# Expert output in four blocks of 32 partitions, scattered to the residual by four row tiles at once

## What was changed

The expert's output is copied by one ScalarE instruction in the layout in which it leaves the down matmuls (four blocks of 32 partitions, three groups of 256 columns). Gg repeats each group's 32 columns four times, so that its transpose stands in all four blocks; that takes six transposes for two, and wider selections on VectorE. The scatter is 24 matmuls of 32 x 128 with 256 columns, row tile j for the output columns from 256j, accumulated over the three groups, in one excursion behind the first quad. In the loop a piece is 256 columns of both token halves, in the end 512 columns of one half, and the result leaves by four stores for two.

```diff
--- before.py
+++ after.py
@@ -265,10 +265,11 @@
         av = v3(take(512), 2)
         avT = take(512).rearrange("p (b f s) -> p b f s", b=2, f=2)
         xgT = v3(take(KT * CAP), KT)
-        ys = take(1024)
+
+        ys = v3(take(3 * 256), 3)
         G = v3(take(TT * CAP), TT)
-        Gg = v3(take(TT * CAP), TT)
-        GT = v3(take(256), TT)
+        Gg = take(TT * 3 * P).rearrange("p (a g j s) -> p a g j s", a=TT, g=3, j=4)
+        GT = take(TT * 3 * P).rearrange("p (a g t) -> p a g t", a=TT, g=3)
         rt = take(1024)
         sil3 = v3(take(3 * FC), 3)
         av3 = v3(take(3 * FC), 3)
@@ -425,7 +426,7 @@
         prod_ready = flag("prod_ready", 9)
         turn_full = flag("turn_full", 6)
         turned = flag("turned", 6)
-        ys_ready = flag("ys_ready", 2)
+        ys_ready = flag("ys_ready", 1)
         router_s = flag("router_s", 2)
         router_d = flag("router_d", 2)
         router_a = flag("router_a", 1)
@@ -610,7 +611,9 @@
                     do(tt_op(pw[:, 0, 0:n], pw[:, 0, 0:n], pw[:, 0, 0:n], ALU.mult))
                     do(tt_op(pw[:, 0, 0:n], pw[:, 0, 0:n], pw[:, 2, 0:n], ALU.subtract))
 
-        LAST_BANKS = (0, 1, 2, 7)
+        def scatter_place(j, tt, last):
+
+            return (4 * tt + j, 0) if last else (4 + j, 256 * tt)
 
         block = ctx.enter_context(nc.Block())
 
@@ -703,10 +706,11 @@
                 experts(1 + NE, 1)
                 experts(1 + 2 * NE, 2)
                 sp.wait_ge(x_added.sem, 3 * (4 * NE + 4))
-            for tt in range(TT):
-                sp.wait_ge(x_added.sem, 4 * NE + 2 * tt + 2)
-                sp.dma_start(out[tt * P:(tt + 1) * P, :], x[:, tt, :]).then_inc(out_sem, 16)
-            sp.wait_ge(out_sem, 16 * TT)
+            for i in range(4):
+                tt, at = i // 2, 512 * (i % 2)
+                sp.wait_ge(x_added.sem, 4 * NE + i + 1)
+                sp.dma_start(out[tt * P:(tt + 1) * P, at:at + 512], x[:, tt, at:at + 512]).then_inc(out_sem, 16)
+            sp.wait_ge(out_sem, 16 * 4)
 
 
         @block.tensor
@@ -1076,16 +1080,19 @@
                 mm(ps[:, 5, 0:8], ones[:], sel[:, 0:8], start=True, stop=False)
                 mm(ps[:, 5, 0:8], ones[:], sel[:, 8:16], start=False, stop=True).then_inc(router_s.sem, 1)
 
-            def scatter(ve, qs, banks=(7, 3, 7, 3)):
-
-                for q in qs:
-                    if q == 0:
-                        pe.wait_ge(ys_ready.sem, 2 * ve + 2)
-                        pe.wait_ge(gt_ready.sem, ve + 1)
-                    if banks[q] in banks[:q]:
-                        pe.wait_ge(x_added.sem, 4 * ve + q - 1)
-                    mm(ps[:, banks[q], :], GT[0:CAP, q // 2, :], ys[0:CAP, (q % 2) * 512:(q % 2) * 512 + 512],
-                       start=True, stop=True).then_inc(sc_full.sem, 1)
+            def scatter(ve, last=False):
+
+                pe.wait_ge(ys_ready.sem, ve + 1)
+                pe.wait_ge(gt_ready.sem, ve + 1)
+                for tt in range(TT):
+                    for g in range(3):
+                        for j in range(4):
+                            rows = slice(GROUP * j, GROUP * j + GROUP)
+                            b, at = scatter_place(j, tt, last)
+                            ins = mm(ps[:, b, at:at + 256], GT[rows, tt, g, :], ys[rows, g, :],
+                                     start=(g == 0), stop=(g == 2))
+                            if g == 2 and (j % 2 if last else tt):
+                                ins.then_inc(sc_full.sem, 1)
 
             def gather(v):
 
@@ -1171,16 +1178,15 @@
                 def expert(e, last):
                     v, ve = e - 1, e - 1 + ps_no
                     pe.wait_ge(xg_ready.sem, 2 * v + 2)
-                    gate_up(v, 0, (0, 1))
-                    scatter(ve, (0, 1))
-                    gate_up(v, 0, (2,))
-                    scatter(ve, (2, 3))
-                    gate_up(v, 0, (3,))
+                    gate_up(v, 0, range(GUQ))
+                    scatter(ve)
 
                     gate_up(v, 1, (0, 1))
                     pe.wait_ge(x_added.sem, 4 * ve + 4)
                     for tt in range(TT):
-                        ins = pe.transpose(ps[0:CAP, 6, tt * P:(tt + 1) * P], Gg[:, tt, :], ident[:])
+                        for g in range(3):
+                            four = Gg[:, tt, g].rearrange("p j s -> p (j s)")
+                            ins = pe.transpose(ps[:, 5 + tt, g * P:(g + 1) * P], four, ident[:])
                     ins.then_inc(gt_full.sem, 1)
                     turn(v, 0)
                     gate_up(v, 1, (2, 3))
@@ -1205,7 +1211,7 @@
                     expert(e, False)
                 expert(first + NE - 1, True)
 
-                scatter(first + NE - 1 + ps_no, range(4), LAST_BANKS)
+                scatter(first + NE - 1 + ps_no, True)
 
 
             pe.wait_ge(ident_ready.sem, 1)
@@ -1508,13 +1514,8 @@
                         turned_copy(v, 1)
                         gates(v, 2)
                         turned_copy(v, 2)
-                        for j in range(4):
-                            steps_done(act, v, ("d", D_UNITS - 1), (j,))
-                            for g in range(3):
-                                ins = act.copy(ys[GROUP * g:GROUP * g + GROUP, 256 * j:256 * j + 256],
-                                               ps[GROUP * j:GROUP * j + GROUP, 4 + g, 0:256])
-                            if j % 2:
-                                ins.then_inc(ys_ready.sem, 1)
+                        steps_done(act, v, ("d", D_UNITS - 1))
+                        act.copy(ys, ps[:, 4:7, 0:256]).then_inc(ys_ready.sem, 1)
 
                 experts(1, 0)
                 act.wait_ge(router_d.sem, 2)
@@ -2161,18 +2162,23 @@
                 do(ts(ovf[:], rmx[:, 0:1], float(CAP), None, ALU.is_gt), router_d)
 
             def choose(col, f):
-
+                four = bc(v3(iota[:, 0:CAP], 3), [P, 3, 4, GROUP], 2)
                 for a in range(2):
                     ts(G[:, a, :], iota[:, 0:CAP], rpos[:, a, bass.ds(col, 1)], rsel[:, a, bass.ds(col, 1)],
                        ALU.is_equal, ALU.mult)
-                    ins = ts(Gg[:, a, :], iota[:, 0:CAP], rpos[:, a, bass.ds(col, 1)], rgate[:, a, bass.ds(col, 1)],
+                    ins = ts(Gg[:, a], four, rpos[:, a, bass.ds(col, 1)], rgate[:, a, bass.ds(col, 1)],
                              ALU.is_equal, ALU.mult)
                 ins.then_inc(f.sem, 1)
 
-            def add_pieces(ve, qs, banks=(7, 3, 7, 3)):
-                for q in qs:
-                    dve.wait_ge(sc_full.sem, 4 * ve + q + 1)
-                    tt_op(residual(q), residual(q), ps[:, banks[q], :], ALU.add).then_inc(x_added.sem, 1)
+            def add_pieces(ve, last=False):
+
+                for i in range(4):
+                    dve.wait_ge(sc_full.sem, 4 * ve + i + 1)
+                    if last:
+                        to, piece = v3(residual(i), 2), ps[:, 2 * i:2 * i + 2, 0:256]
+                    else:
+                        to, piece = x[:, :, 256 * i:256 * i + 256], v3(ps[:, 4 + i, :], 2)
+                    tt_op(to, to, piece, ALU.add).then_inc(x_added.sem, 1)
 
             def products(v, q):
                 for r in range(3):
@@ -2182,9 +2188,8 @@
 
             def experts(first, ps_no):
                 choose(0, g_ready)
-                dve.memset(GT[0:CAP], 0.0).then_inc(gt_ready.sem, 1)
-                for hf in range(2):
-                    dve.memset(ys[0:CAP, hf * 512:(hf + 1) * 512], 0.0).then_inc(ys_ready.sem, 1)
+                dve.memset(GT, 0.0).then_inc(gt_ready.sem, 1)
+                dve.memset(ys, 0.0).then_inc(ys_ready.sem, 1)
                 if ps_no == 0:
                     count_overflow()
                 with dve.Fori(first, first + NE) as e:
@@ -2193,14 +2198,14 @@
                         dve.wait_ge(gat_full.sem, 2 * v + r + 1)
                         tt_op(xgT[:, 4 * r:4 * r + 4, :], v3(ps[:, r, 0:4 * CAP], 4),
                               bc(pp(1, "ln_ffn", 4 * r, 4), [P, 4, CAP], 2), ALU.mult).then_inc(xg_ready.sem, 1)
-                    add_pieces(ve, range(4))
+                    add_pieces(ve)
                     products(v, 0)
                     dve.wait_ge(gt_full.sem, e)
-                    dve.tensor_copy(GT[0:CAP], v3(ps[0:CAP, 6, 0:2 * P], 2)).then_inc(gt_ready.sem, 1)
+                    dve.tensor_copy(GT, ps[:, 5:7, 0:3 * P].rearrange("p a (g t) -> p a g t", g=3)).then_inc(gt_ready.sem, 1)
                     choose(e - first + 1, g_ready)
                     products(v, 1)
                     products(v, 2)
-                add_pieces(first + NE - 1 + ps_no, range(4), LAST_BANKS)
+                add_pieces(first + NE - 1 + ps_no, True)
 
             experts(1, 0)
             over = dve.value_load(ovf[0:1, 0:1])
```

## The program it belongs to

```python
def moe_swiglu(h, router_w, router_b, w_gate, w_up, w_down):
    ...
    def expert_block(args):
        xb, e = args
        return (jax.nn.silu(xb @ w_gate[e]) * (xb @ w_up[e])) @ w_down[e]

    ys = lax.map(expert_block, (xs, block_exp)).reshape(cap, dm)
    ys = ys * slot_gate[:, None].astype(ys.dtype)
    out = jax.ops.segment_sum(ys, slot_tok, num_segments=n_tok)
    return out.reshape(bsz, seq, dm)
```

## The kernel as it stood

| what | before |
|---|---|
| time, median of three runs | 1586.08 us (1586.0 to 1588.79) |
| profiled execution, its own time | 1582.96 us |
| its span | 1581.2 us |
| TensorE matmuls busy | 1461.3 us, 92% |
| VectorE busy | 442.5 us, 28% |
| ScalarE busy | 220.1 us, 14% |
| scatter matmuls (L1087), 72 instructions | 38.2 us, 660 ns each |
| adds to the residual (L2175), 36 of 128 x 512 | 24.8 us, 688 ns each |
| copies to ys (L1514), 96 of 32 x 256 | 34.9 us, 364 ns each |

### Its profile

One profiled execution on the slowest core, in us unless ns is written; L12 is line 12 of the kernel. 1 busy time (PEld: TensorE's weight loads), 2 busy tenths in 40 slices (PEclk: granted clock), 3 DMA queues, 4 the chain that ended last, 5 costly groups with the idle time before them and its releaser, 6 DMA issues.

```text
span 1581.2 us, 29775 instructions
## 1 busy us (share of the span) xinstructions
PE 1461.3 (92%) x12138; PEld 798.1 (50%) x12138; DVE 442.5 (28%) x886; ACT 220.1 (14%) x485; POOL 212.1 (13%) x418
## 2 busy tenths in 40 slices
PE   7878888999998989898998998989989989899997
PEld 6657764444445867665343452443534524435343
DVE  7997763000002496754100100001001000010000
ACT  2123121100001132220001101010011010110101
POOL 5743248300001223200000000000000000000000
PEclk9899899999999999997999999999999999999998
DMA  7211013454443421011897997979979979799894
GB/s 281 82 54 55 27 41 126 140 154 149 147 155 100 141 73 54 28 54 54 311 390 273 342 386 269 376 292 332 393 263 351 378 270 384 286 338 394 326 383 183
DMA packets 95445, 349.27 MB, mean 221 GB/s; under 512 B 10832, under 2 KB 10832, under 8 KB 95312
## 3 DMA queue, kind: packets, MB, share of 16 engines
q1 hardware_dynamic: 95312, 347.29, 59.8%
HBM read 346.20 MB, written 1.05 MB: 220 GB/s over the span
## 4 chain that ended last, share of the span: by engine, by line
PE 78%; DVE 16%; issue 3%; ACT 1%; POOL 1%; DMA 0%; ACTq 0%; DVEq 0%; POOLq 0%
PE ps L1126 30%; PE ps L1164 14%; PE ps L1015 9%; PE ps L1042 5%; PE ps L738 3%; PE ps L1087 2%; PE ps L1097 2%; PE ps L985 2%; DVE arena L1983 1%; PE ps L1141 1%; PE ps L877 1%; DVE arena L1965 1%; DVE arena L1966 1%; DVE arena L1862 1%; PE ps L995 1%
## 5 line engine op out<-in xcount | busy, mean ns | idle before, releaser
L1126 PE MATMUL ps<-ring,arena 128*32 128x512 f32 (+1 forms) x4608 | 479.8, 571 | 35.3 <-issue 29.1
L1126 PEld LDWEIGHTS ps<-ring,arena 128*32 128x32 f32 x4608 | 160.1, 112 | 342.2 <-issue 325.6
L1164 PE MATMUL ps<-ring,arena 128*32 128x256 f32 x4224 | 232.5, 379 | 0.0
L1164 PEld LDWEIGHTS ps<-ring,arena 128*32 128x32 f32 x4224 | 136.3, 110 | 92.0 <-issue 4.8
L1015 PE MATMUL ps<-ring,arena 128*128 128x512 f32 x352 | 154.7, 593 | 3.2 <-DVE arena L1739 1.8
L738 PE MATMUL ps<-arena,ring 128*128 128x256 f32 x576 | 131.7, 389 | 2.1 <-DVE arena L1739 2.1
L738 PEld LDWEIGHTS ps<-arena,ring 128*128 128x128 f32 x576 | 111.9, 196 | 22.9 <-issue 3.8
L2181 DVE TENSOR_TENSOR arena<-arena,ps 128x256 f32<-128x256 f32 (+1 forms) x72 | 26.6, 397 | 320.7 <-ACT arena L1500 320.7
L2175 DVE TENSOR_TENSOR x<-x,ps 128x512 f32<-128x512 f32 x36 | 24.8, 688 | 298.0 <-PE ps L1087 298.0
L1015 PEld LDWEIGHTS ps<-ring,arena 128*128 128x128 f32 x352 | 65.9, 190 | 82.7 <-issue 80.7
L1042 PE MATMUL ps<-ring,arena 128*128 128x512 f32 x176 | 77.4, 593 | 0.7 <-ACT arena L1477 0.7
(11 more groups left out here) (375 smaller groups left out, 1295.0 us busy)
## 6 DMA issues: line engine op xcount, KB each, us to landing
ring<-in_gu_moe SPq DMA_DIRECT2D x352, 512.0 KB, 6.2
ring<-in_d_moe SPq DMA_DIRECT2D x176, 512.0 KB, 6.9
ring<-in_mix_w SPq DMA_DIRECT2D x60, 516.0 KB, 4.3
ring<-in_gu_dense SPq DMA_DIRECT2D x44, 512.0 KB, 3.5
ring<-in_d_dense SPq DMA_DIRECT2D x22, 512.0 KB, 3.5
sw<-in_small_w SPq DMA_DIRECT2D x2, 928.0 KB, 10.4
x<-in_x SPq DMA_DIRECT2D x2, 512.0 KB, 4.1
out_x<-x SPq DMA_DIRECT2D x2, 512.0 KB, 3.9
```

Source lines behind the costliest of these rows:

```text
L1126: ins = mm(o, xgT[:, k, cols(g)], m, start=(k == 0), stop=(k == KT - 1))
L1164: ins = mm(ps[cols(j), 4 + g, 0:256], stationary(q, u, g), w[:, 256 * j:256 * j + 256], start=(u == 0), stop=(u == D_UNITS - 1))
```

## On the chip

Run time went up by 0.6%.

The changed kernel took 1594.6 us (median of four runs, 1591.7 to 1597.4) against 1586.04 us (four runs, 1583.6 to 1588.8) for the kernel before: ratio 1.006, 95% interval 1.0035 to 1.0085, so 8.6 us slower.

The account below looks back on a forecast made before the run. TensorE was taken to bound the expert stage. 1586 + 9 for the experts - 8 at the end gave 1587 us with the clock kept, 1599 to 1609 us with it lost; likeliest 1600 us, range 1585 to 1612 us.

Parts of the forecast that it names:

- TensorE bounds the expert stage, so what is added to its path adds to the time: Expert stage: TensorE runs nearly without a pause and hardly ever waits for weights, so additions to its path cost time.
- One row-tiled scatter of 3.3 us with its switches for 4.1 us: Each expert: one excursion replaces two; six multiplications deep in four row groups take 3.3 us with switches, against some 4.1.
- The pause grows from 1.60 to 2.8 us, +1.2 us: Each expert, after the scatter: TensorE waits about 2.8 us, 2.4 us of VectorE adds and 0.4 us of one product.
- Four more transposes, 0.5 us: Each expert: four more transposes of Gg cost TensorE about 0.5 us.
- Half clock behind the pause costs 12 to 22 us, likelier than not: After each expert's pause: half clock for three to six microseconds costs 1.5 to 2.8 us an expert.
- The end gives back 8 us: Kernel's end: copies fall from 4.51 to about 0.7 us, last excursion from 6.51 to 3.2 us at full clock.
- smaller stores: Kernel's end: smaller last stores save perhaps 0.6 us, counted within the -8 us.
- +1.1 us an expert, +9 us in all: Expert stage: total added time over eight experts, without any effect on the clock.
- the two cases: Whole kernel: 1587 us with TensorE's clock kept through the pauses, 1599 to 1609 us with it lost.

## Looking back

### Why the prediction was right or wrong

The main cause of the 8.6 us: in each expert TensorE stands still for 2.88 us ahead of the second quad, 0.69 us before the change, because VectorE adds the four pieces of the scatter, all finished at the same moment, before it makes the products that TensorE needs. With those two calls of VectorE swapped and nothing else changed the kernel took 1568.3 us, 26 us less, and was 1.3% faster than the kernel before.

- **TensorE bounds the expert stage, so what is added to its path adds to the time.** Right. With the pause made 1.03 us longer by clears of unused memory the kernel took 1613.1 us; 8.2 us of the added 18.5 are the pause itself, 8 to 10 us are clock.
- **One row-tiled scatter of 3.3 us with its switches for 4.1 us.** Right in kind, somewhat too high: 48 instructions took 2.87 us, and where no wait followed, the next group began 2.80 us after the first of them, 0.233 us a pass of four side by side; the saving was about 1.3 us an expert, forecast as 0.8. Four row tiles together are as quick as one row group alone, which took 1.12 us for four instructions in layer 0 of the kernel before, some 0.25 us each once the 0.37 us of a single one are taken off. The Trainium skill, "TensorE: Matmul & The Clock Gate", section "Measured speedup vs the span model", gives a speedup of 3.07 for four row tiles of 32 rows with 512 columns. This case has 256 columns and accumulates over three groups; by the two paces above (0.233 us for four, 0.25 us for one) the gain is about the full four, so here the measurement is better than the page's figure.
- **The pause grows from 1.60 to 2.8 us, +1.2 us.** The mechanism was right, the size of the growth wrong. 1.60 us is the idle time of the weight loads and 2.8 us was compared with it as if it were the same thing. Measured alike, weight loads waited 1.60 and then 3.29 us, matmuls 0.69 and then 2.88 us: 1.7 and 2.2 us more. The too small saving of the scatter hid it, and their sum came out at +0.87 us an expert for a forecast of +0.4.
- **Four more transposes, 0.5 us.** Right: 0.43 us in the last expert.
- **Half clock behind the pause costs 12 to 22 us, likelier than not.** This is the step that failed. Two pauses of eight lost the clock in one execution and three of eight in another, at 1.4 to 1.7 us each, 3 to 5 us in all. The row it rested on, one idle 2.90 us in layer 0 with eight matmul instructions of 2.04 us behind it (1.13 us behind an idle 1.83 us), was a single pause, and the loss was then laid on all eight. That pause stood in a stage with many gaps, those of the experts behind some 24 us of unbroken matmuls; whether this sets them apart no run shows. With the pause made 3.91 us long six of eight lost the clock, and it cost 13 us.
- **The end gives back 8 us.** The copies and the scatter did so (3.5 and 3.6 us; the granted clock over the scatter was 0.57 before and 1.00 now). The term that was missing is the one that hurts in the loop too: four adds queue behind a scatter whose pieces come quickly, the last ends 1.3 us after the last matmul, and with 0.25 us more from the last add to the end of the span, 0.8 us are lost there instead of 0.6 gained by smaller stores. 6.3 us in all.
- **+1.1 us an expert, +9 us in all: 1587 us with the clock kept, 1599 to 1609 us with it lost, likeliest 1600 us.** The terms do not add up to this: 0.8 us less, 1.2 and 0.5 us more are +0.9 us an expert, +7 us in all. Measured were +1.30 and +10.4 us. The 1594.6 us lie between the two cases, and inside the range of 1585 to 1612 us because it spanned both. The likeliest value allowed 13 us for the clock, 8 to 10 us too many, but it put the experts 1.4 us too low, the gain at the end 1.7 us too high and the first gather at nothing (0.7 us). These misses have opposite signs, so that it came within 5 us is in part luck.
- **Not in the sum:** the wider selection on VectorE ahead of the first gather, 0.7 us once.

The terms as measured: 10.4 us for the experts, 3 to 5 us of clock behind the pauses, 0.7 us ahead of the experts, less 6.3 us at the end: 8 to 10 us, for 8.6 measured. Two things are left out. The six jumps at the loop's end, with the slower first quads behind them, took 42.7 and 41.5 us in two traces of the kernel before, 40.2 and 45.3 us in two of the changed one, so they move by as much within a kernel as between the two. And the experts began at 747.8 and 751.1 us before, 751.7 and 752.8 us after; beyond the 0.7 us it is open whether any of this belongs to the change.

The rival causes fell. The row-tiled scatter and its transposes together are not what loses the time: they are all still there in the kernel of 1568.3 us. The place behind the first quad is harmless by itself: with the old scatter moved there and nothing else the kernel took 1585.65 us, ratio 1.0005 (0.9985 to 1.0025), with a pause of 1.11 us. With the new scatter moved ahead of the quad's last quarter it took 1574.1 us, pause 0.69 us.

The Trainium skill, "TensorEngine Tiling (Array Packing)", section "PSUM Bottleneck", warns that tiling speeds up TensorE but not the emptying of PSUM, which may then set the pace. The traces agree, with the point that it was the order of the emptying and not its amount: the same four adds, 2.5 us, cost nothing once they stood behind the products.

### What to carry to other kernels

When matmuls are made quicker by row tiles, ask when each result is complete: tiles that run side by side finish together, and the engine that empties them can get all its work at once. Here each piece of the loop spanned both token halves, so that none was complete before the last pass (first add 2.9 us after the scatter's start); at the kernel's end, with pieces of one half each, it was 1.6 us. If that engine also makes the input of the next matmuls, put that first in its queue and the emptying second; here this was worth three times the loss that the change brought. And when a pause is compared with an earlier one, take both from the same kind of row, since a wait of the weight loads and a wait of the matmuls differ (by 0.9 us in the kernel before, by 0.4 us in the changed one).

### What was not expected of the hardware

Pauses of equal length did not cost equal clock. Behind 2.88 us of idle TensorE the granted clock stayed at 1.00 or went to about 0.5, five times of sixteen over two executions; behind 3.91 us, in one execution, it fell six times of eight. Behind the pauses of 0.69 us (24 in three traces) and 1.11 us (eight in one) it never did: all these second quads took 10.5 to 10.6 us. In the kernel with 3.91 us, stretches of idle and following matmuls show both:

```profile
1106.00:1108.80 2.80, 0.00 (x0) 0.74 1.03 417
1108.90:1112.00 3.10, 3.10 (x16) 0.50 0.51 202
...
1322.00:1324.30 2.30, 0.00 (x0) 1.00 1.03 422
1324.30:1327.30 3.00, 2.99 (x28) 1.00 0.35 138
```

The clock fell already during the first pause (0.74 on average over it) and not at all in the second. What distinguishes the two was not tried.
